# A two-layer hybrid decoder trunk: the last layer on its output's columns alone, token squares summed by GpSimd, unread matmuls ahead of the ranking

## Chip, cores and metric

The kernel runs on one core of a Trainium2 chip. The time is that of the device for one launch, in microseconds, median of three runs. Weights and activations lie in HBM, laid out by the host; everything else happens in one program with an instruction stream for each engine and semaphores between them.

## The reference

The input has 256 tokens of width 1024; 16 learned meta tokens are put ahead of them, so both layers work on 272. Each layer is

```python
h = h + hybrid_mixer(rmsnorm(h, norm_mix[l]), ...)      # mLSTM and a short convolution side by side
h = h + hier_moe(rmsnorm(h, norm_ffn[l]), ...)
...
return rmsnorm(h, norm_final)[:, N_META:]
```

In the mixer one projection gives q, k, v, two gate rows, the mLSTM's output gate and four convolution streams. Per head (4, key width 128, value width 256) a query weighs all keys up to its own position by a decay; the result is divided by the larger of |den| and a floor exp(-m), normed over its head, scaled and gated. The convolution branch is `sigmoid(g_c) * (cb * conv3(cc * cx))` and reaches two positions back. Both are added and go through one output projection. The expert part takes for each token the best of 4 groups and the best two of its 4 experts (16 experts, SwiGLU, inner width 256), weighted by softmaxes. Only the last 256 tokens of the last layer are returned; of its first 16 positions the keys and values are needed by others, and of two of them the convolution's input.

## The kernel before

Activations lie as (128 rows of features) x (8 blocks k) x (272 tokens), `h_t` and `norm_buf`. The host cuts the mixer's weights into tiles of 128 outputs: per head 14 (Q, K, two each of V, GM, CX, CC, CB, GC), 56 in all, and 8 (`m`) for the output projection. A tile arrives as float32 in a ring of seven; ScalarE makes its float16 part `w_hi` (L583), VectorE the rest `w_lo` (L855), and TensorE multiplies three times for each of 8 k, `three()` (L1386 to L1388), in 24 matmuls whose moving side is all 272 tokens. Tiles alternate between two PSUM banks `acc`, and TensorE waits until tile n-2 was read.

All orders are written out by hand, one instruction stream for each engine. Between the tiles of a head TensorE does the head's own work: turning v (L1666), scores (L1674, three key blocks of 128, 128 and 16 tokens, causal widths 272, 144 and 16), the numerator `num` (L1683: for query tile t the key blocks s <= t), and turning the normed result `hm` (L1690, tiles of 128, 128 and 16 tokens for each of two halves v). Between them ScalarE squares and scales hm, VectorE computes the `stat` rows and the convolution (L1134 to L1191), and GpSimd one power for each head (L567). At a layer's start `decay_arguments` turns `a_floor` (L1409) and then waits for VectorE's `g_parts` before L1414.

Behind the projection's tiles m stands `turn_h(l, k)`: router logits (L1427), the mean of squares for each token (L1434: ScalarE squares `h_t` into `norm_buf[k]`, L731, and TensorE multiplies by a column of 1/1024, once for each k and token tile) and the transposes of `h_t` to token rows (L1445). Its token tiles are `TILE_AT[l]`, starts 0, 128 and 144: three, the last overlapping. After k = 7 ScalarE and VectorE rank the experts (L1253 to L1274, `sel`), TensorE counts positions (L1721, L1725), VectorE marks slots (L927), and the early gather (L1742) and `gather` (L1485) collect each expert's 64 slots: per k one matmul of 256 slots for every part of `token_parts(l)`, five with three tiles and four with two. A quad of four experts is then: gate and up (L1559), `turn_hid` (L1530), `down` (L1543) of pair 0, `gather` side 0 for the next quad, `down` of pair 1 behind VectorE's split of its weights (L922), gather side 1, `turn_slots` (L1510, L1518) and `combine` (L1452), where VectorE adds to `h_t` (L1005). At the end TensorE takes the mean square (L1381), VectorE scales (L888) and eight DMAs store.

`keep_clock(n)` (L1420) issues n float32 matmuls into `acc[1]` that nobody reads: 7 at the start, 8 ahead of each layer. A float32 matmul shows as two records in the trace, a transpose as one.

Of the kernel before, what the change touches and what calls it, by code (L numbers as in the profile page):

```python
# [31 lines left out]
ALU = mybir.AluOpType  # L32
# [3 lines left out]
P = 128  # L36
DEPTH = 2
# [25 lines left out]
FIRST = [0] * DEPTH  # L63
# [7 lines left out]

X_SCALE = 8.0
# [24 lines left out]
DENSE = HEADS * PER_HEAD + KT  # L97
RING = 7
# [62 lines left out]
def build(nc, h_in, params, norm_final, dense_w, moe_w, out):  # L161
    with ExitStack() as ctx:
# [35 lines left out]
        a_col = sb("a_col", [P, TT, GROWS])  # L198
# [123 lines left out]
        sq_tok_ready = sem("sq_tok_ready")  # L322
        ms_tok_ready = sem("ms_tok_ready")
# [205 lines left out]
        def _(pool):  # L529
# [27 lines left out]
            for l in range(DEPTH):  # L557
                for i, h in enumerate(DECAY_ORDER):
                    pool.wait_ge(decay_ready, (l * HEADS + i + 1) * TT)
                    for s in range(TT):  # L560
# [3 lines left out]
                            .then_inc(decay_masked, 1)  # L564
                for h in range(HEADS):
                    pool.wait_ge(var_ready, l * HEADS + h + 1)
                    pool.tensor_tensor(stat[:, 4, :], stat[:, 3, :], half[:, :], ALU.pow).then_inc(pow_ready, 1)  # L567
# [3 lines left out]
        def _(act):  # L571
# [13 lines left out]
            def rms(i):  # L585

                act.wait_ge(ms_ready, i + 1)
                act.activation(rstd[:, :], misc[:, 0:T], ACT.Ln, bias=eps[:, 0:1]).then_inc(ln_ready, 1)
                act.wait_ge(ln_ready, i + 1)
                act.activation(rstd[:, :], rstd[:, :], ACT.Exp, scale=-0.5).then_inc(rstd_ready, 1)  # L590
# [18 lines left out]
            def head(l, h):  # L609
# [3 lines left out]
                for i in range(PER_HEAD):  # L613
# [9 lines left out]
                    if i == CC0:  # L623
                        act.wait_ge(num_ready, hd + 1)
                        for t in range(TT):
                            act.activation(hm[:, t, :], num[:, t, 0:DV], ACT.Square,
                                           accum_out=ssq[:, t:t + 1]).then_inc(ssq_ready, 1)
                        act.activation(den[:, :], num[:, :, DV], ACT.Copy).then_inc(ssq_ready, 1)
                    if i == CB0:
                        act.wait_ge(f_ready, hd + 1)  # L630
                        for t in range(TT):
                            act.activation(hm[:, t, :], num[:, t, 0:DV], ACT.Copy,  # L632
                                           scale=stat[:, 5, t:t + 1]).then_inc(hm_ready, 1)
                    if i in (GM0, GM0 + 1, CX0, CX0 + 1, GC0, GC0 + 1):
# [7 lines left out]
                        act.activation(dst[:, i % 2, :], acc[i % 2][:, 0:T], func, scale=UNSCALE)\  # L642
# [22 lines left out]
            def spill_rounds(l, first, last):  # L665

                with act.Fori(first, last) as rd:
                    with act.Fori(0, QUADS) as q:
# [28 lines left out]
                        for k in range(KT):  # L697
                            ins = act.activation(norm_buf[:, k, :], h_t[:, k, :], ACT.Square)
# [11 lines left out]
            for l in range(DEPTH):  # L710
# [98 lines left out]
                for k in range(KT):  # L809
                    act.wait_ge(h_added, ((l + 1) * QUADS - 1) * KT + k + 1)  # L810
                    act.activation(norm_buf[:, k, :], h_t[:, k, :], ACT.Square).then_inc(sq_ready, 1)
# [12 lines left out]
        def _(dve):  # L824
# [54 lines left out]
            def norm(i, gain, l=None):  # L879
# [7 lines left out]
                for k in range(KT):  # L887
                    dve.scalar_tensor_tensor(norm_buf[:, k, :], h_t[:, k, :], gain[:, k:k + 1], rstd[:, :],  # L888
# [92 lines left out]
            def take_back():  # L981

                return dve.tensor_copy(back[:, :, :],
                                       misc_h[:, BACK_AT:BACK_AT + 2 * T].rearrange("p (a t) -> p a t", a=2))
# [19 lines left out]
            def add_expert(m):  # L1004
# [849 lines left out]
```

## Time and profile before

| what | value |
|---|---|
| three runs | 748.53, 744.25, 746.09 us, median 746.09 |
| profiled execution | 748.47 us, span 746.40 us |
| TensorE busy | 705.8 us (95%) |
| VectorE, ScalarE, GpSimd busy | 458.4, 335.7, 16.9 us |
| mean granted TensorE clock | 0.971 |
| DMA | 171 MB, 229 GB/s over the span |

Busy shares are unions over time, while the durations of single matmuls overlap: dense matmuls last 280 ns each, but start closer together. The distance of starts is what one costs. PE is TensorE, PEld its weight loads, DVE VectorE, ACT ScalarE, POOL GpSimd.

### The profile page before, as it was taken

Reading aid. Unit: us, or ns where it says so; the run is one execution under the profiler, and the core shown is the slowest. Engines: PE = TensorE matmul, PEld = TensorE weight load, DVE = VectorE, ACT = ScalarE, POOL = GpSimd, SP = SyncE. Lnnn points to the kernel's source line nnn. Section 1 sums busy time; section 2 is a strip of 40 time slices with the busy share of each in tenths; the row PEclk is TensorE's granted clock in tenths of the full one; section 3 lists DMA queues with packets and bytes.
Section 4 is the critical chain, followed back from the end, with each engine's and each line's share of the span. In section 5 each row is a group of like instructions: output and inputs, shape, how many; then the busy total and the mean of one; then the engine's idle time right before and its main releaser. Section 6 shows DMA issues by size and latency. Waiting matters only on the chain.

```text
span 746.4 us, 13223 instructions
## 1 busy us (share of the span) xinstructions
PE 705.8 (95%) x5374; PEld 504.1 (68%) x5374; DVE 458.4 (61%) x844; ACT 335.7 (45%) x581; POOL 16.9 (2%) x53
## 2 busy tenths in 40 slices
PE   8999999999997999999769999999999979999984
PEld 5788888888786464554447888888888954554533
DVE  6757466573744676767557674846656356767754
ACT  6464344444512572563636434434436134563642
POOL 2100000000000000000001000000000000000000
PEclk8999999999998999999989999999999989999997
DMA  8448849384420599996514495884835009999911
GB/s 301 148 139 315 303 161 392 104 324 149 144 83 1 184 408 409 409 408 258 179 59 133 153 381 180 305 304 149 292 108 188 12 1 346 409 408 409 405 52 57
DMA packets 48160, 171.15 MB, mean 229 GB/s; under 512 B 5472, under 2 KB 6496, under 8 KB 48096
## 3 DMA queue, kind: packets, MB, share of 16 engines
q1 hardware_dynamic: 48096, 170.26, 61.6%
q8 instruction: 45, 0.74, 0.4%
q14 instruction: 19, 0.16, 0.1%
HBM read 169.19 MB, written 1.05 MB: 228 GB/s over the span
## 4 chain that ended last, share of the span: by engine, by line
PE 85%; DVE 8%; ACT 4%; issue 2%; DVEq 0%; POOL 0%; ACTq 0%; POOLq 0%
PE acc L1386 15%; PE acc L1559 15%; PE acc L1387 15%; PE acc L1388 15%; PE num L1452 4%; PE num L1683 3%; PE num L1543 3%; DVE raw L922 3%; PE misc L1381 2%; PE acc L1543 2%; PE misc L1434 1%; PE misc L1427 1%; PE b_s L1485 1%; PE b_t L1485 1%; ACT norm_buf L651 1%
## 5 line engine op out<-in xcount | busy, mean ns | idle before, releaser
L1386 PE MATMUL acc<-x_parts,w_hi 128*128 128x272 f16 x896 | 250.7, 280 | 0.3
L1388 PE MATMUL acc<-x_parts,w_lo 128*128 128x272 f16 x896 | 250.4, 280 | 0.0
L1387 PE MATMUL acc<-x_parts,w_hi 128*128 128x272 f16 x896 | 250.4, 280 | 0.0
L855 DVE SCALAR_TENSOR_TENSOR w_lo<-raw,w_hi 128x1024 f16<-128x1024 f32 x128 | 154.6, 1219 | 38.5 <-ACT w_hi L583 38.4
L583 ACT ACTIVATE w_hi<-raw 128x1024 f16<-128x1024 f32 x128 | 130.0, 1053 | 30.3 <-DMA raw<-dense_w 30.2
L1559 PE MATMUL acc<-m_raw,x_parts 128*64 128x512 f32 x512 | 113.8, 596 | 0.0
L1386 PEld LDWEIGHTS acc<-x_parts,w_hi 128*128 128x128 f16 x896 | 88.1, 98 | 22.8 <-issue 6.6
L1388 PEld LDWEIGHTS acc<-x_parts,w_lo 128*128 128x128 f16 x896 | 87.8, 98 | 16.3
L1387 PEld LDWEIGHTS acc<-x_parts,w_hi 128*128 128x128 f16 x896 | 87.7, 98 | 15.4
L1559 PEld LDWEIGHTS acc<-m_raw,x_parts 128*64 128x64 f32 x512 | 35.1, 137 | 66.2 <-issue 65.4
L1005 DVE TENSOR_TENSOR h_t<-num,h_t 128x272 f32<-128x272 f32 x64 | 26.8, 439 | 23.4 <-PE num L1452 22.7
L922 DVE SCALAR_TENSOR_TENSOR raw<-raw,norm_buf 128x1024 f16<-128x1024 f32 x32 | 37.7, 1220 | 4.7 <-ACT norm_buf L651 4.7
L1386 PE MATMUL acc<-y_hi,w_hi 128*128 128x272 f16 x128 | 36.4, 284 | 1.1 <-issue 1.1
L922 DVE SCALAR_TENSOR_TENSOR w_lo<-m_raw,w_hi 128x1024 f16<-128x1024 f32 x32 | 37.0, 1217 | 0.0
L1388 PE MATMUL acc<-y_hi,w_lo 128*128 128x272 f16 x128 | 36.3, 284 | 0.0
L1387 PE MATMUL acc<-y_lo,w_hi 128*128 128x272 f16 x128 | 36.3, 284 | 0.0
L1134 DVE SCALAR_TENSOR_TENSOR u<-acc,scratch 128x272 f32<-128x272 f32 x16 | 7.0, 438 | 46.9 <-PE acc L1388 46.9
L1452 PE MATMUL num<-v_flat,y_hi 128*128 128x272 f16 x128 | 32.2, 288 | 3.3 <-DVE y_lo L1001 2.5
L632 ACT ACTIVATE v_flat<-num,stat 128x256 f32<-128x256 f32 x24 | 9.6, 471 | 56.2 <-DVE stat L1172 56.2
L781 ACT ACTIVATE sig_m<-acc,slot_gate 128x256 f32<-128x256 f32 x16 | 7.6, 473 | 58.8 <-PE acc L1559 58.8
L1452 PE MATMUL num<-v_flat,y_lo 128*128 128x272 f16 x128 | 31.9, 286 | 0.0
L651 ACT ACTIVATE norm_buf<-raw 128x1024 f16<-128x1024 f32 x32 | 31.9, 1047 | 0.0
(250 smaller groups left out, 904.0 us busy)
## 6 DMA issues: line engine op xcount, KB each, us to landing
m_raw<-moe_w SPq DMA_DIRECT2D x160, 512.0 KB, 10.4
raw<-dense_w SPq DMA_DIRECT2D x128, 512.0 KB, 4.6
raw<-moe_w SPq DMA_DIRECT2D x32, 512.0 KB, 15.1
h_t<-h_in SPq DMA_DIRECT2D x4, 272.0 KB, 3.7
out_t<-norm_buf SPq DMA_DIRECT2D x8, 128.0 KB, 2.0
prm_all<-params SPq DMA_DIRECT2D x1, 293.0 KB, 5.4
fin_gain<-norm_final SPq DMA_DIRECT2D x1, 4.0 KB, 4.0
```

Of the source, the lines that this page charges most:

```text
L583: act.activation(w_hi[:, slot, :], raw[:, raw_slot(n), :], ACT.Copy, scale=W_SCALE).then_inc(hi_done, 1)
L651: act.activation(down_hi[p][:, i, :], down_slot(p, i), ACT.Copy, scale=W_SCALE)\
L855: dve.scalar_tensor_tensor(w_lo[:, slot, :], raw[:, raw_slot(n), :], W_SCALE, w_hi[:, slot, :], ALU.mult, ALU.subtract).then_inc(lo_done, 1)
L922: dve.scalar_tensor_tensor(down_lo[p][:, i, :], down_slot(p, i), W_SCALE, down_hi[p][:, i, :], ALU.mult, ALU.subtract).then_inc(down_split, 1)
L1005: return dve.tensor_tensor(h_t[:, m, :], num[:, (m + 2) % 3, 0:T], h_t[:, m, :], ALU.add)
L1386: pe.matmul(dst, hi, rhi, start=first, stop=False)
L1387: pe.matmul(dst, hi, rlo, start=False, stop=False)
L1388: return pe.matmul(dst, lo, rhi, start=False, stop=last)
L1452: mm = pe.matmul(num[:, (m + 2) % 3, 0:T], part[:, p, m * P:(m + 1) * P], back[:, p, :], start=(p == 0 and part is ys_hi), stop=(p == 1 an ...
L1543: mm = pe.matmul(y_ps(p, dh)[rows, :], hid_part[:, p, f, rows], w[:, f * 2 + e, dh * 512:(dh + 1) * 512], start=(f == 0 and part == 0), st ...
L1559: mm = pe.matmul(acc[p][e * SLOTS:(e + 1) * SLOTS, :], xg[:, k, at:at + SLOTS], gu_slot(p, kp * 2 + e)[:, k % 2 * 512:(k % 2 + 1) * 512], ...
L1683: mm = pe.matmul(num[:, t, 0:DV + 1], s_w[0:T_SIZE[s], s, t * P:(t + 1) * P], v_n[0:T_SIZE[s], s, :], start=(s == 0), stop=(s == t))
```

## The change

`FIRST` gives the first token of each layer's own output: 0 in layer 0, 16 in the last layer. From it follow two token tiles (`TILE_AT[1]` = 16, 144) instead of three, and slices: `wanted` for each projection tile (272 columns for K and V, 258 for CX and CC, 256 else), `kept` for what is added to `h_t`, `causal` for scores, `normed` for the final norm. Query tiles of the last layer start at 16 and 144, so the floor's columns are turned once more at these starts.

In both layers the squares of k = 1 to 6 are added onto those of k = 0 by GpSimd, and TensorE takes the mean over tokens only in `turn_h(l, 7)`: of the sum, then of k = 7. `keep_clock(6)` is new after `turn_h(l, 7)` in both layers, and ahead of layer 0 it is 2 instead of 8. The rest of the diff puts the same slices into the other operations, among them `combine`, `take_back` and the rounds for overfull experts, which the inputs don't reach.

```diff
-FIRST = [0] * DEPTH
+FIRST = [0] * (DEPTH - 1) + [N_META]
 TILE_AT = [R_START if first == 0 else list(range(first, T, P)) for first in FIRST]
+Q_TILES = [(T_START, T_SIZE) if first == 0 else (TILE_AT[l], [P] * len(TILE_AT[l])) for l, first in enumerate(FIRST)]
...
+def wanted(l, i):
+    if i in (K, V0, V0 + 1):
+        return slice(0, T)
+    if i in (CX0, CX0 + 1, CC0, CC0 + 1):
+        return slice(max(FIRST[l] - (CONV_K - 1), 0), T)
+    return slice(FIRST[l], T)
+def kept(l):
+    return slice(FIRST[l], T)
+def normed(i):
+    return slice(0 if i < DEPTH else N_META, T)
+def q_tiles_before(l, h):
+    return sum(HEADS * len(Q_TILES[i][0]) for i in range(l)) + h * len(Q_TILES[l][0])
+def causal(l, s):
+    first = max(FIRST[l], T_START[s])
+    return slice(first, T), slice(CAUSAL_AT[s] + first - T_START[s], CAUSAL_AT[s] + CAUSAL_W[s])
...
# GpSimd
-                    pool.tensor_tensor(stat[:, 4, :], stat[:, 3, :], half[:, :], ALU.pow).then_inc(pow_ready, 1)
+                    pool.tensor_tensor(stat[:, 4, 0:q_tiles], stat[:, 3, 0:q_tiles], half[:, 0:q_tiles], ALU.pow).then_inc(pow_ready, 1)
+                for k in range(1, KT - 1):
+                    pool.wait_ge(sq_tok_ready, l * KT + k + 1)
+                    if k > 1:
+                        pool.wait_ge(sq_summed, l * (KT - 2) + k - 1)
+                    pool.tensor_tensor(norm_buf[:, 0, kept(l)], norm_buf[:, 0, kept(l)], norm_buf[:, k, kept(l)], ALU.add)\
+                        .then_inc(sq_summed, 1)
...
# ScalarE (rms and the squares of the norms likewise with normed(i))
-                    act.activation(norm_buf[:, k, :], h_t[:, k, :], ACT.Square).then_inc(sq_tok_ready, 1)
+                    act.activation(norm_buf[:, k, kept(l)], h_t[:, k, kept(l)], ACT.Square).then_inc(sq_tok_ready, 1)
...
# VectorE (the other operations of a head likewise with mine = kept(l), stat_of(i), causal(l, s))
-                return dve.tensor_tensor(h_t[:, m, :], num[:, (m + 2) % 3, 0:T], h_t[:, m, :], ALU.add)
+                return dve.tensor_tensor(h_t[:, m, kept(l)], num[:, (m + 2) % 3, kept(l)], h_t[:, m, kept(l)], ALU.add)
...
# TensorE
-                return three(acc[n % 2][:, 0:T], w_hi[:, slot, cols], w_lo[:, slot, cols], rhi[:, k, :], rlo[:, k, :],
+                at = wanted(l, n % PER_HEAD if n < HEADS * PER_HEAD else None)
+                return three(acc[n % 2][:, at], w_hi[:, slot, cols], w_lo[:, slot, cols], rhi[:, k, at], rlo[:, k, at],
                              k == 0, k == KT - 1)
...
-                for t in range(TT):
-                    mm = pe.transpose(misc[:, t * P:(t + 1) * P], a_floor[:, t * P:(t + 1) * P], ident[:, :])
+                blocks = [t * P for t in range(TT)] + (Q_TILES[l][0] if FIRST[l] else [])
+                for i, at in enumerate(blocks):
+                    mm = pe.transpose(misc[:, i * GROWS:(i + 1) * GROWS], a_floor[0:GROWS, at:at + P],
+                                      ident[0:GROWS, 0:GROWS])
...
-                pe.wait_ge(sq_tok_ready, l * KT + k + 1)
-                for t, at in enumerate(TILE_AT[l]):
-                    mm = pe.matmul(misc[:, MS_AT + t:MS_AT + t + 1], norm_buf[:, k, at:at + P], mean[:, 0:1],
-                                   start=False, stop=(k == KT - 1), skip_group_check=True)
                 if k == KT - 1:
+                    pe.wait_ge(sq_summed, (l + 1) * (KT - 2))
+                    for t, at in enumerate(TILE_AT[l]):
+                        pe.matmul(misc[:, MS_AT + t:MS_AT + t + 1], norm_buf[:, 0, at:at + P], mean[:, 0:1],
+                                  start=False, stop=False, skip_group_check=True)
+                    pe.wait_ge(sq_tok_ready, (l + 1) * KT)
+                    for t, at in enumerate(TILE_AT[l]):
+                        mm = pe.matmul(misc[:, MS_AT + t:MS_AT + t + 1], norm_buf[:, KT - 1, at:at + P], mean[:, 0:1],
+                                       start=False, stop=True, skip_group_check=True)
                     mm.then_inc(ms_tok_ready, 1)
...
-                keep_clock(8)
+                keep_clock(8 if l else 2)
...
-                            for t in range(TT):
-                                for s in range(t + 1):
-                                    mm = pe.matmul(num[:, t, 0:DV + 1], s_w[0:T_SIZE[s], s, t * P:(t + 1) * P],
-                                                   v_n[0:T_SIZE[s], s, :], start=(s == 0), stop=(s == t))
+                            for t, at in enumerate(Q_TILES[l][0]):
+                                key_blocks = [s for s in range(TT) if T_START[s] < at + P and T_START[s] < T]
+                                for s in key_blocks:
+                                    mm = pe.matmul(num[:, t, 0:DV + 1], s_w[0:T_SIZE[s], s, at:at + P],
+                                                   v_n[0:T_SIZE[s], s, :], start=(s == 0), stop=(s == key_blocks[-1]))
...
-                                for t in range(TT):
-                                    mm = pe.transpose(bank[:, t * P:t * P + T_SIZE[t]],
-                                                      hm[0:T_SIZE[t], t, v * P:(v + 1) * P],
-                                                      ident[0:T_SIZE[t], 0:T_SIZE[t]])
+                                for t, (at, n) in enumerate(zip(*Q_TILES[l])):
+                                    mm = pe.transpose(bank[:, at:at + n], hm[0:n, t, v * P:(v + 1) * P], ident[0:n, 0:n])
...
                 turn_h(l, KT - 1)
+                keep_clock(6)
```

## Rows read from the trace of the kernel before

**Rows 1.** Page, part 4: shares of the chain that ended last, by engine
```profile
PE 85%; DVE 8%; ACT 4%; issue 2%; DVEq 0%; POOL 0%; ACTq 0%; POOLq 0%
```

**Rows 2.** Stages of layer 1: length, busy (count) by engine, PEclk, DMA share, GB/s
```profile
382.00:566.00 184.00, 182.87 (x1496) 149.80 (x1496) 111.04 (x187) 79.98 (x138) 6.20 (x16) 1.00 0.60 213
566.00:601.00 35.00, 34.36 (x303) 30.26 (x300) 14.93 (x22) 12.24 (x20) 0.00 (x0) 1.00 0.18 57
...
614.00:726.00 112.00, 108.60 (x751) 52.51 (x750) 75.21 (x129) 55.15 (x90) 0.00 (x0) 1.00 0.86 338
726.00:746.00 20.00, 10.53 (x56) 6.42 (x50) 8.35 (x19) 6.56 (x13) 0.00 (x0) 0.78 0.16 53
```

**Rows 3.** Timeline of PE in the heads: start, length (us), what, count
```profile
518.29 0.54 PE L1690 MATMUL b_s<-ident,v_flat 128*128 128x128 f32 x3
...
519.29 0.29 PE L1386 MATMUL acc<-x_parts,w_hi 128*128 128x272 f16 x1
...
549.77 0.28 PE L1386 MATMUL acc<-x_parts,w_hi 128*128 128x272 f16 x1
...
550.81 0.28 PE L1386 MATMUL acc<-x_parts,w_hi 128*128 128x272 f16 x1
```

**Rows 4.** The chain that ended last, in pieces: start, us, what (head 2)
```profile
501.65 2.80 PE num L1683 x12
```

**Rows 5.** The same, behind an output projection tile
```profile
575.66 0.58 PE misc L1427 x6
576.24 0.65 PE misc L1434 x6
576.89 0.39 PE num L1445 x3
```

**Rows 6.** The chain and one timeline row of PE, at the ranking
```profile
605.15 0.66 DVE scratch L1267
...
606.31 0.20 PE L1721 MATMUL misc<-sel,before 128*128 128x16 f16 x1 [3.00 <-DVE sel L1274]
...
607.75 1.04 PE acc L1742 x4
...
610.96 0.85 ACT x_parts L661 x2
```

**Rows 7.** The chain in the second quad of the experts
```profile
663.54 2.37 DVE raw L922 x2
...
668.64 1.09 PE b_t L1485 x10
669.73 0.28 PE misc L1510 x12
670.01 0.36 PE misc L1518 x6
...
671.40 0.45 DVE h_t L1005
```

**Rows 8.** Short stretches, columns as in rows 2
```profile
208.00:211.40 3.40, 3.40 (x34) 3.35 (x32) 1.76 (x3) 0.43 (x1) 0.00 (x0) 1.00 0.84 260
211.40:214.80 3.40, 3.40 (x17) 2.44 (x17) 0.00 (x0) 0.00 (x0) 0.00 (x0) 0.50 0.10 39
...
603.90:607.30 3.40, 0.41 (x9) 0.32 (x9) 2.87 (x12) 0.06 (x1) 0.00 (x0) 0.51 0.01 2
607.30:610.70 3.40, 2.94 (x14) 2.10 (x15) 3.10 (x14) 0.00 (x0) 0.00 (x0) 0.50 0.00 0
...
712.00:714.00 2.00, 2.00 (x12) 0.57 (x8) 0.54 (x2) 0.00 (x0) 0.00 (x0) 1.00 0.03 12
```

**Rows 9.** Groups: line, engine, operation, shapes, count | busy us, mean ns | idle before
```profile
L855 DVE SCALAR_TENSOR_TENSOR w_lo<-raw,w_hi 128x1024 f16<-128x1024 f32 x128 | 154.6, 1219 | 38.5 <-ACT w_hi L583 38.4
...
L567 POOL TENSOR_TENSOR stat<-stat,half 128x3 f32<-128x3 f32 x8 | 6.8, 852 | 299.3 <-DVE stat L1162 299.3
...
L562 POOL TENSOR_SCALAR_AFFINE_SELECT norm_buf<-norm_buf 128x128 f32<-128x128 f32 x16 | 4.4, 293 | 240.9 <-ACT norm_buf L606 240.3
```

More of the change, by code:

```diff
@@ L697, in spill_rounds @@
                         for k in range(KT):
-                            ins = act.activation(norm_buf[:, k, :], h_t[:, k, :], ACT.Square)
+                            ins = act.activation(norm_buf[:, k, normed(l + 1)], h_t[:, k, normed(l + 1)], ACT.Square)
                         ins.then_inc(spill_step, 1)
@@ L810, in _ @@
                     act.wait_ge(h_added, ((l + 1) * QUADS - 1) * KT + k + 1)
-                    act.activation(norm_buf[:, k, :], h_t[:, k, :], ACT.Square).then_inc(sq_ready, 1)
+                    act.activation(norm_buf[:, k, normed(l + 1)], h_t[:, k, normed(l + 1)], ACT.Square).then_inc(sq_ready, 1)
                     if k == 2 and l + 1 < DEPTH:
@@ L887, in norm @@
                 for k in range(KT):
-                    dve.scalar_tensor_tensor(norm_buf[:, k, :], h_t[:, k, :], gain[:, k:k + 1], rstd[:, :],
+                    dve.scalar_tensor_tensor(norm_buf[:, k, normed(i)], h_t[:, k, normed(i)], gain[:, k:k + 1], rstd[:, normed(i)],
                                              ALU.mult, ALU.mult).then_inc(x_ready, 1)
@@ L979, in take_slot_gates, with take_back @@
                     slot_gates(e).then_inc(slot_gate_ready, 1)
-            def take_back():
-                return dve.tensor_copy(back[:, :, :],
-                                       misc_h[:, BACK_AT:BACK_AT + 2 * T].rearrange("p (a t) -> p a t", a=2))
+            def take_back(l):
+                return dve.tensor_copy(back[:, :, kept(l)],
+                                       misc_h[:, BACK_AT:BACK_AT + 2 * T].rearrange("p (a t) -> p a t", a=2)[:, :, kept(l)])
             def silu(p):
@@ L1056, in spill_rounds @@
                             spill_wait(dve, it, 31 + 2 * m)
-                            dve.tensor_tensor(h_t[:, m, :], num[:, 0, 0:T], h_t[:, m, :], ALU.add)\
+                            dve.tensor_tensor(h_t[:, m, kept(l)], num[:, 0, kept(l)], h_t[:, m, kept(l)], ALU.add)\
                                .then_inc(spill_step, 1)
@@ L1380, in mean_square @@
                 pe.wait_ge(sq_ready, i * KT + k + 1)
-                mm = pe.matmul(misc[:, 0:T], mean[:, :], norm_buf[:, k, :], start=(k == 0), stop=(k == KT - 1))
+                mm = pe.matmul(misc[:, normed(i)], mean[:, :], norm_buf[:, k, normed(i)], start=(k == 0), stop=(k == KT - 1))
                 if k == KT - 1:
@@ L1448, in turn_h, with combine_pair @@
                         mm.then_inc(h_turned, 1)
-            def combine_pair(m, p):
+            def combine_pair(l, m, p):
                 for part in (ys_hi, ys_lo):
-                    mm = pe.matmul(num[:, (m + 2) % 3, 0:T], part[:, p, m * P:(m + 1) * P], back[:, p, :],
+                    mm = pe.matmul(num[:, (m + 2) % 3, kept(l)], part[:, p, m * P:(m + 1) * P], back[:, p, kept(l)],
                                    start=(p == 0 and part is ys_hi), stop=(p == 1 and part is ys_lo))
@@ L1608, in spill_rounds @@
                                 for part in (ys_hi, ys_lo):
-                                    mm = pe.matmul(num[:, 0, 0:T], part[:, p, bass.ds(m * P, P)], back[:, p, :],
+                                    mm = pe.matmul(num[:, 0, kept(l)], part[:, p, bass.ds(m * P, P)], back[:, p, kept(l)],
                                                    start=(p == 0 and part is ys_hi), stop=(p == 1 and part is ys_lo))
@@ L1613, in spill_rounds @@
                         for k in range(KT):
-                            mm = pe.matmul(misc[:, 0:T], mean[:, :], norm_buf[:, k, :], start=(k == 0),
+                            mm = pe.matmul(misc[:, normed(l + 1)], mean[:, :], norm_buf[:, k, normed(l + 1)], start=(k == 0),
                                            stop=(k == KT - 1))
```

111 lines of the change are left out of this document (61 added, 50 removed).

## The prediction

> **What bounds the kernel now.** I read four views. The chain that ended last comes first: TensorE holds 85% of it, VectorE 8%, ScalarE 4% [rows 1]. The stage table says where: in the second layer TensorE is busy for 182.87 of 184 us in the heads, 34.36 of 35 in the output projection and 108.60 of 112 in the experts, while VectorE is busy for 111, 15 and 75 us of the same stretches; only the end, 726 to 746, is a chain over all engines [rows 2]. So work taken from TensorE in the first three stages comes off the time, except just ahead of a wait that keeps its own date. The chain in single pieces, with the timeline beside it, shows the price of each piece and where those waits are [rows 3 to 7]. DMA isn't the bound: from 712 on it moves nothing [rows 8], and TensorE keeps working on landed weights for another 14 us [rows 2].
>
> The sum is made against the profiled execution, 748.47 us (span 746.40 and 2.07 around it), 2.4 above the median of 746.09.
>
> **Second layer, heads.** Nine dense matmuls of 272 columns take 550.81 - 549.77 = 1.04 us, 115.6 ns each [rows 3]; matmuls of 256 columns take 1.09/10 = 109 ns [rows 7]. That is 6.6 ns for 16 columns, 5.8 for 14. Each head has 14 tiles of 24 matmuls: Q and two each of GM, CB and GC lose 16 columns, CX and CC 14, K and V nothing. Four heads: 672 x 6.6 ns + 384 x 5.8 ns = 4.4 + 2.2 = 6.7 us. The numerator is 12 records in 2.80 us [rows 4] (a float32 matmul is two records). Two query tiles meet 2 + 3 key blocks, before 1 + 2 + 3, so 10 records: 2 x 0.233 x 4 heads = 1.9. Turning hm takes 519.29 - 518.29 = 1.00 us for six transposes, two of them of 16 tokens only [rows 3]; afterwards it is four full ones at 0.39/3 = 0.13 [rows 5], 0.52 us: 4 x 0.48 = 1.9. Scores lose 16 float32 columns, 0.03 a head, 0.1. Of the sum, 10.6, I drop 0.2 for the first head's Q tile, because the decay arguments behind it wait for VectorE. **10.4 us.** ScalarE and VectorE lose a third of their work on hm and its statistics as well, so what they must deliver (w_lo at 1.22 us a tile [rows 9] under tiles of still 2.6 us) stays ahead.
>
> **Second layer, output projection.** Eight tiles, 192 x 6.6 ns = 1.3 us. Behind each tile but the last stand the router logits (6 records, 0.58 us), the token squares (6 records, 0.65) and transposes (0.13 each) [rows 5]. Squares go for k = 0 to 6, logits fall to 4 records, eight transposes go: 7 x (0.65 + 0.19) + 8 x 0.13 = 6.9. **8.2 us.** For k = 7 there are 4 logit records and 4 + 4 square records instead of 6 + 6: nothing. Cover: VectorE's and ScalarE's 15 and 12 us in a stage that shrinks to 27 [rows 2].
>
> **Second layer, ranking and first gather.** After the squares comes a chain of small VectorE operations on token tiles, two tiles instead of three. The longest, the reduction at 605.15, takes 0.66 us [rows 6]; a third less data may save 0.2 there and as much in all the others, 0.4 by estimate. The early gather holds 14 matmuls between 607.75 and ScalarE's first copy at 610.96, 0.23 us each at half clock [rows 6]; 12 remain: 0.45. The other half of the gather falls from 20 to 16: 4 x 0.109 = 0.44. **1.3 us.**
>
> **Second layer, experts.** Turning the slots is 18 short records in 0.28 + 0.36 us [rows 7], 12 afterwards: 0.21 x 4 = 0.85. The second side of the gather saves 0.44 in three quads, 1.3. The combination is 32 matmuls a quad, 6.6 ns each: 0.84. The first side saves nothing: behind it the down projection waits for VectorE's split (2.37 us, until 665.91) [rows 7], whose date comes from the hidden activations turned before the gather; the 0.44 x 3 becomes a longer wait. **3.0 us** (none to 4.3). The wait for h_t [rows 7] follows the pair it needs and moves with it. The last chain, from 726 on, works on 6% fewer columns, part of it on transfers and fixed costs: **0.4** (0 to 1).
>
> **First layer.** Columns stay. Squares go for seven k: 7 x 0.65 = 4.55. The last one doubles, 12 records for 6, and stands on the ranking's path: -0.65. **3.9 us.**
>
> **GpSimd's sum** runs beside the projection. No row has such an add. From below, its affine select of 128 columns takes 0.293 us, 0.62 for 272 by length; from above, a power of 3 columns takes 0.852 us [rows 9], 77 by length. I take 0.6 to 0.9, as the select has the nearer size; one add comes with each output tile, 4 us apart, and all but the last square are there well before 601. It costs nothing. By the Trainium skill, page "GPSIMD Engine Reference", section 3.1, an elementwise add with two inputs takes about 2.6 cycles an element, an estimate of 0.6 us here; by it the sum is the same. The same page says in section 1 that GpSimd shares SBUF interfaces with VectorE instructions that have two SBUF inputs, as w_lo's has; were VectorE held for each add, it would still have the cover of rows 2.
>
> **The clock.** Between 211.4 and 214.8 the granted clock is half (1.2 GHz) with TensorE busy throughout; the 3.4 us before held two rounds of logits and squares, nearly all of them tiny matmuls [rows 8]. With the squares gone these rounds are shorter by 40%: I count this dip out, **1.7 us** (0 to 1.7). Around both rankings it falls as well, at 603.9 after TensorE's wait has begun, and the first gather runs at half until 610.7, 3 us of work that takes 1.5 at 2.4 GHz [rows 8]. Six unread matmuls (12 records, 1.3 us at full clock, 2.6 at half) lie in a wait of 3.0 us [rows 6], so they delay nothing, even in the second layer where it is 0.4 shorter. Whether they keep the clock depends on where the ranking falls against its changes: 0 to 3.0 us for both layers, I take **1.0**, since the rest of the wait stays empty. Six fewer at the start stand in a wait for the norm: 0, within 1.7 either way if the clock changes there. The narrower a_floor transposes stand ahead of a wait: 0.
>
> **Sum:** 10.4 + 8.2 + 1.3 + 3.0 + 0.4 + 3.9 + 1.7 + 1.0 = 29.9, 748.5 - 29.9 = 718.6. If the median run hasn't the dip at 211, it is 746.1 - 28.2 = 717.9. I say **718.0**.
>
> **Rivals.** *The waits take over.* In the experts stage the slots and second-side savings could end in the wait for the down outputs' low parts, and in the projection VectorE or ScalarE could become late. For it: 0.44 a quad is lost that way already. Against it: the busy shares of rows 2. Price: the 3.0 of the experts and some 1.5 of the projection: 722.5.
>
> *Fewer columns don't shorten a matmul in proportion.* Each dense matmul has its own weight load. For it: only two widths are in the trace, and the 256 ones belong to another stage. Against it: they do run at 109 ns, each with a load of its own. Price: two thirds of the 8.0 us of dense columns, 5.4: 723.5. The Trainium skill, page "TensorE: Matmul & The Clock Gate", section "Back-to-back issue gap", gives for streams of weight load and matmul 81 ns at 128 columns and 131 at 512, an eighth of a nanosecond a column; by that rule the columns save 2.5 us instead of 8.0. Rows 3 and 7 speak against it.
>
> *The unread matmuls hold the clock in both rankings,* and the end sees no dip either: 3.0 instead of 1.0 and 1 more: 715.
>
> *Slower than before: GpSimd's sum is late.* In both layers the last squares' matmuls wait for six adds in a row. The squares of k = 1 to 6 come over 24 us, so it decides from 4 us an add, and the whole gain is gone at 6.5 us an add (2 x (6 x 6.5 - 24) = 30): from there over 748. Only the length rule from the power operation (77 us) gives such a price. *The change doesn't act:* small parts of it could, the column cut can't, as it stands in the instructions themselves.
>
> **Chances.** Forecast 0.66 (715.5 to 720.5), clock held 0.10, waits 0.12, columns 0.05, a mix of smaller misses beyond 724 or below 713 0.05, GpSimd late 0.02. Range 713 to 724. Over 0.5% faster 0.97, within 0.5% (about what this kernel's measurement can tell from none) 0.01, slower 0.02.
>
> **What would show it.** Heads' stage in the second layer 10 us shorter, 109 ns a dense matmul; turn-hm 0.5; pieces behind a projection tile 1.6 -> 0.7 (second layer) and 1.0 (first); no dip near 211; first-side gather followed by a wait longer by 0.4; GpSimd adds under 1 us, done before 600; the ranking of the first layer later by 0.65 after its last tile. I am wrong if heads gain under 8 us, or if TensorE waits in the projection.

## The result, and the profile after

The changed kernel takes 712.36 us (median of 4 runs, 711.54 to 713.64) against 746.17 for the kernel before (744.25 to 748.53), a ratio of 0.955 with an interval of 0.952 to 0.958. The profiled execution took 713.64 us with a span of 711.9; the profiled one of before took 748.47 and 746.4. It is faster, as forecast, but by 34.8 us between the two profiled executions instead of 29.9, and the median lies 0.6 below the range.

First the stages of the second layer in the changed kernel, in the same columns as [rows 2]: stretch and length, busy time of PE, PEld, DVE, ACT and POOL, granted clock, DMA share, GB/s. The stretches begin and end at the same pieces of work as there.

```profile
371.30:546.30 175.00, 173.00 (x1477) 147.37 (x1477) 112.55 (x195) 79.50 (x131) 5.60 (x16) 0.99 0.63 222
546.30:572.80 26.50, 25.98 (x240) 23.23 (x237) 13.94 (x20) 11.15 (x18) 6.21 (x6) 1.00 0.27 89
584.40:693.60 109.20, 104.46 (x703) 49.33 (x702) 72.07 (x121) 54.46 (x90) 0.00 (x0) 1.00 0.87 347
693.60:711.90 18.30, 8.47 (x56) 5.56 (x50) 8.11 (x19) 6.42 (x13) 0.00 (x0) 0.86 0.18 59
```

The heads fell from 184 to 175 us, the projection from 35 to 26.5, the experts from 112 to 109.2, and TensorE is as full in each as it was. The heads' clock is 0.99: a stretch at 1.2 GHz at their very start is in it, which the kernel before had ahead of them (below).

The chain of waits of the changed kernel, behind one output projection tile (compare [rows 5]), and the numerator of a head (compare [rows 4]); columns are start, length and what:

```profile
559.34 0.36 PE misc L1483 x4
559.70 0.26 PE num L1505 x2
...
486.59 2.37 PE num L1744 x10
```

Pieces behind a tile: 0.36 + 0.26 = 0.62 instead of 0.58 + 0.65 + 0.39 = 1.62. The timeline of PE at the turning of hm and around it (compare [rows 3]):

```profile
502.04 0.38 PE L1751 MATMUL b_s<-ident,v_flat 128*128 128x128 f32 x2
502.25 0.38 PE L1751 MATMUL b_t<-ident,v_flat 128*128 128x128 f32 x2
502.47 0.27 PE L1439 MATMUL acc<-x_parts,w_hi 128*128 128x256 f16 x1
...
536.67 0.27 PE L1441 MATMUL acc<-x_parts,w_lo 128*128 128x256 f16 x1
...
538.63 0.27 PE L1441 MATMUL acc<-x_parts,w_lo 128*128 128x256 f16 x1
```

Turning hm takes 502.47 - 502.04 = 0.43 us instead of 1.00. Between the last two lines 18 matmuls begin: 1.96/18 = 109 ns each. So the columns came off in proportion.

GpSimd's adds, from the groups of instructions on POOL (busy us and mean ns; 12 of them), stand in the profile of the changed kernel like this:

```profile
L608 POOL TENSOR_TENSOR norm_buf<-norm_buf 128x272 f32<-128x272 f32 (+1 forms) x12 | 12.6, 1047 | 53.4 <-ACT norm_buf L775 53.4
```

The 12 starts lie between 206.4 and 570.0 us, six of them in each layer's projection. The median of 1.19 us hides two kinds. Two adds of the first layer, with what VectorE does at the first of them:

```profile
212.48 1.22 DVE L899 SCALAR_TENSOR_TENSOR w_lo<-raw,w_hi 128x1024 f16<-128x1024 f32 x1
213.11 1.21 POOL L608 TENSOR_TENSOR norm_buf<-norm_buf 128x272 f32<-128x272 f32 x1 [3.47 <-ACT norm_buf L775]
...
220.56 0.76 POOL L608 TENSOR_TENSOR norm_buf<-norm_buf 128x272 f32<-128x272 f32 x1 [2.52 <-ACT norm_buf L775]
```

The first four adds of each layer begin in the middle of a VectorE split of this form, with two inputs from SBUF, and take 1.19 to 1.21 us; the last two of each layer meet none, at most one that reads PSUM and SBUF (L1257), and take 0.73 to 0.77. The split itself takes 1.22 us either way. POOL always waits for ScalarE's squares, and PE waits for POOL only at the very start (1.1 us, for its constants), never for an add.

The place where the profile shows something that the prediction doesn't have is the boundary of the two layers. The chain of waits of the kernel before, from the last mean-square matmul on ("issue" is time in which the engine waited for nothing that the profile shows):

```profile
372.59 0.73 PE misc L1381 x2
373.32 5.64 issue
378.96 3.53 PE acc L1420 x16
382.49 0.22 PE misc L1386
```

and of the changed kernel:

```profile
365.61 0.72 PE misc L1434 x2
366.34 1.25 issue
367.58 2.05 PE acc L1476 x16
369.64 0.22 PE misc L1439
369.86 2.01 issue
371.87 0.28 PE misc L1440
```

From the end of the mean squares to the gates' first matmul it was 9.2 us and is 3.3, to the second one 5.5. The instructions are the same in both: the jump over the spill rounds, eight unread matmuls (16 records), the gates. What differs is where they lie in TensorE's code. In both, TensorE is held up until about 5.5 us behind the mean squares (5.64 and 5.53): the kernel before stands idle until then, the changed one runs its unread matmuls and one more inside that time. The jump has records of its own, one for each layer (shortest, median and longest ns, starts of the first and the last), first of the kernel before, then of the changed one:

```profile
L1781 PEldq COMPARE_BRANCH  x2: 347/2570/4792, 374.1 to 739.0; - x2
...
L1841 PEldq COMPARE_BRANCH  x2: 327/348/368, 367.2 to 704.6; - x2
```

The first layer's jump, at 374.1, takes 4.79 us in the kernel before and 0.37 in the changed one.

Stage by stage, from the starts of the same matmuls in the two timelines (us saved):

| stretch | forecast | first pair of traces | later traces |
|---|---|---|---|
| start to the first head's last tile, layer 1 | 0 | 1.2 | 0 |
| output projection, layer 1 | 4.55 + 1.7 | 6.36 | 4.68 without a dip in the kernel before |
| ranking, layer 1 | -0.65 | -0.67 | -0.67 |
| first gather, layer 1 | part of 1.0 | 0.1 | 1.5 to 1.7 |
| last gate-up matmul of layer 1 to the last tile of layer 2's first head | 2.4 | 4.35 | 5.7 |
| the other three heads | 8.0 | 8.16 | 8.16 |
| output projection, layer 2 | 8.2 | 8.7 | 8.7 without a dip |
| ranking and first gather, layer 2 | 1.3 + part of 1.0 | 1.4 | 2.4 |
| experts, layer 2 | 3.0 | 2.8 | 2.8 |
| end, behind the last gate-up matmul | 0.4 | 2.1 | 0.1 to 1.9 |

(Layer 1 and 2 are the first and the second.)

### The profile page after: what moved, and what is told of

Its sections match the earlier page's. It is cut to its first block, busy times and chain, and to the rows that moved or that the text cites. A ratio compares the mean times of both kernels' runs of the same rounds, so it can differ in the third digit from the quotient of the medians.

```text
span 711.9 us, 12893 instructions
## 1 busy us (share of the span) xinstructions
PE 674.3 (95%) x5212; PEld 484.8 (68%) x5212; DVE 450.3 (63%) x832; ACT 330.9 (46%) x566; POOL 28.8 (4%) x65
## 4 chain that ended last, share of the span: by engine, by line
PE 85%; DVE 8%; ACT 4%; issue 2%; DVEq 0%; POOL 0%; ACTq 0%; POOLq 0%
PE acc L1619 16%; PE acc L1439 16%; PE acc L1440 15%; PE acc L1441 15%; PE num L1512 4%; PE num L1603 3%; PE num L1744 3%; DVE raw L966 3%; PE misc L1434 2%; PE acc L1603 2%; PE b_s L1545 1%; ACT norm_buf L695 1%; DVE w_lo L899 1%; PE misc L1483 1%; PE b_t L1545 1%
## 5 line engine op out<-in xcount | busy, mean ns | idle before, releaser
L1439 PE MATMUL acc<-x_parts,w_hi 128*128 128x272 f16 (+2 forms) x896 | 248.5, 277 | 0.7 <-ACT sig_m L686 0.6
L1440 PE MATMUL acc<-x_parts,w_hi 128*128 128x272 f16 (+2 forms) x896 | 248.3, 277 | 0.0
L1441 PE MATMUL acc<-x_parts,w_lo 128*128 128x272 f16 (+2 forms) x896 | 248.2, 277 | 0.0
L899 DVE SCALAR_TENSOR_TENSOR w_lo<-raw,w_hi 128x1024 f16<-128x1024 f32 x128 | 154.7, 1219 | 38.1 <-ACT w_hi L625 37.9
L1049 DVE TENSOR_TENSOR h_t<-num,h_t 128x272 f32<-128x272 f32 (+1 forms) x64 | 26.2, 430 | 19.4 <-PE num L1512 18.8
L1439 PE MATMUL acc<-y_hi,w_hi 128*128 128x272 f16 (+1 forms) x128 | 35.3, 276 | 1.1 <-issue 1.1
L1441 PE MATMUL acc<-y_hi,w_lo 128*128 128x272 f16 (+1 forms) x128 | 35.3, 276 | 0.0
L1440 PE MATMUL acc<-y_lo,w_hi 128*128 128x272 f16 (+1 forms) x128 | 35.3, 276 | 0.0
L1187 DVE SCALAR_TENSOR_TENSOR u<-acc,scratch 128x272 f32<-128x272 f32 (+1 forms) x16 | 6.9, 431 | 44.1 <-PE acc L1441 44.1
L1512 PE MATMUL num<-v_flat,y_hi 128*128 128x272 f16 (+1 forms) x128 | 30.9, 282 | 3.3 <-DVE y_lo L1045 2.5
L695 ACT ACTIVATE w_hi<-m_raw 128x1024 f16<-128x1024 f32 x32 | 31.1, 1054 | 0.0
```

Of the source, the lines that this page charges most:

```text
L695: act.activation(down_hi[p][:, i, :], down_slot(p, i), ACT.Copy, scale=W_SCALE)\
L899: dve.scalar_tensor_tensor(w_lo[:, slot, :], raw[:, raw_slot(n), :], W_SCALE, w_hi[:, slot, :], ALU.mult, ALU.subtract).then_inc(lo_done, 1)
L1049: return dve.tensor_tensor(h_t[:, m, kept(l)], num[:, (m + 2) % 3, kept(l)], h_t[:, m, kept(l)], ALU.add)
L1439: pe.matmul(dst, hi, rhi, start=first, stop=False)
L1440: pe.matmul(dst, hi, rlo, start=False, stop=False)
L1441: return pe.matmul(dst, lo, rhi, start=False, stop=last)
```

## The experiments

Two theories for the boundary. **A:** the idle time is the fetching of instructions behind the jump, set by where the code lies. **B:** it is less work, or the chance of one execution. Each kernel below is compared with the kernel before, run beside it. Two traces of one kernel differ by where the clock's half stretches fall, so shorter differences are read stage by stage.

**Both kernels again** (no edit).

> The kernel before, once more. At the layer boundary its first trace shows TensorE idle for 5.64 us after the last matmul of layer one (372.59 + 0.73), then the eight unread matmuls in 3.53 us at half clock. Theory A (the idle time is the fetching of instructions behind the jump over the spill rounds, set by where the code lies): the same 5.6 us, within 0.4, and again about 9.2 us from the last matmul to the end of the unread ones. Theory B (chance of one execution): another length, anywhere between 1 and 6 us. The clock: the half-clock stretches at 211 and 730 and the second half-clock stretch at the start (to 20.3) come again if they belong to the kernel; if they belong to the moment at which the chip looks, some of them are gone in this trace.

> The changed kernel, once more. Theory A: idle time at the layer boundary 1.25 + 2.01 us as in its first trace, the unread matmuls 2.05 us between the two pieces. Theory B: another split and sum. No half clock near 211 and near 730 if their absence belongs to the kernel.

746.62 and 711.84 us. Idle time at the boundary of the kernel before: 5.63 us. In the changed kernel the first piece is 1.20. It belongs to the kernel, not to the execution. The clock is another matter. The second trace of before, in the stretches of [rows 8], and one more:

```profile
208.00:211.40 3.40, 3.40 (x32) 3.22 (x32) 0.79 (x1) 0.12 (x1) 0.00 (x0) 1.00 0.55 186
211.40:214.80 3.40, 3.40 (x33) 3.12 (x31) 1.56 (x2) 0.43 (x1) 0.00 (x0) 1.00 0.00 0
574.80:578.20 3.40, 3.40 (x18) 2.58 (x18) 0.00 (x0) 0.00 (x0) 0.00 (x0) 0.51 0.24 96
```

The dip at 211 isn't there; there is one at 575 instead, in the second layer's projection, among the same thin matmuls. So each of the two traces of before has one dip of 1.7 us (the projection takes 26.5 instead of 24.9) in one of the two projections. No trace of the changed kernel has one, nor any with GpSimd's sum. Of the three other traces with the squares' matmuls below, two have one and one has none. The end is the other way round: the changed kernel's second trace has a stretch at half clock there, as before has, and takes 28.34 us from the last gate-up matmul to the end (before 28.45; its first trace 26.43). So the 2.1 us that the first pair shows at the end, and the 1.2 at the start (62.1 before, 62.5 after, in this pair), don't belong to the change in every execution. At the end it isn't chance alone: four of the seven traces of the changed kernel and its variants take 26.4 to 26.8 us there, and none of the seven others less than 27.1.

**The column cut alone.** Without GpSimd's sum, unread matmuls as before:

```diff
-                keep_clock(8 if l else 2)
+                keep_clock(8)
...
-                keep_clock(6)
...
-                    pe.wait_ge(sq_summed, (l + 1) * (KT - 2))
...
+                pe.wait_ge(sq_tok_ready, l * KT + k + 1)
+                for t, at in enumerate(TILE_AT[l]):
+                    mm = pe.matmul(misc[:, MS_AT + t:MS_AT + t + 1], norm_buf[:, k, at:at + P], mean[:, 0:1],
```

> The column cut alone: the second layer computes only the columns that its output needs, the token squares are summed by matmuls for every k as before, the unread matmuls are where they were before (eight at each layer's start, none in the ranking). By the sums of the prediction: heads 10.4, projection 1.3 dense + 1.3 logits + 1.0 transposes + 1.5 squares = 5.2, ranking 1.3, experts 3.0, end 0.4, together 20.3; with the smaller gain that the first comparison shows in the first head, 18.5. So 746.1 - 19 = 727, ratio 0.975. Theory A for the layer boundary: its TensorE code up to the jump is that of the kernel before, so the idle time is 5.6 us there and nothing is gained. Theory B, or that the cut itself brought the 3.65 us: shorter. The dip near 211 stays.

**GpSimd's sum alone,** all columns: the kernel before with the POOL loop of the diff and the matmuls at k = KT - 1.

> GpSimd's sum alone: all columns in both layers, unread matmuls as before. By the prediction: seven times 0.65 less 0.65 in each layer = 7.8, and 1.7 for the dip near 211: 9.5, so 746.1 - 9.5 = 736.6, ratio 0.987. Theory A: the first layer's TensorE code is shorter by 18 matmuls, as in the changed kernel, so the boundary shows that kernel's 1.25 + 2.01 us of idle time and unread matmuls of 2.05, another 3.7 us: 733, ratio 0.982. Theory B: 736.6 on average. Each GpSimd add under 1 us.

Columns: 725.18 us, ratio 0.971 (0.969 to 0.974), 21 us, as the sum of the prediction has it (20.3). Idle time at the boundary 5.26 us: nothing gained there, though the second layer's work is the smaller one. Sum alone: 732.17 us, 0.981 (0.979 to 0.984), 14 us, of which the prediction explains 9.5 (with the dip's 1.7). Its first layer loses 4.68 us in the projection (24.88 to 20.20) and pays 0.67 in the ranking, the second the same. Of the rest, 3.3 to 3.7 us lie from the last gate-up matmul to the first head's last tile (74.6 instead of 77.8 and 78.2). Its chain of waits there:

```profile
365.99 1.25 issue
367.24 2.05 PE acc L1428 x16
...
369.51 2.04 issue
```

That is the changed kernel's picture, in a kernel whose code ahead of the jump is shorter by the same 18 matmuls. So the cut isn't what brought it. 21 + 14 = 35, and the whole change gave 33.8 us in its first runs and 36.0 in those below, so the two parts add up.

**Code that never runs.** Twelve unread matmuls at the end of the first layer's spill rounds, which are jumped over:

```diff
                 with pe.If(last > first):
                     spill_rounds(l, first, last)
+                    if l == 0:
+                        keep_clock(12)
```

> The changed kernel, timed beside the next three: 712.3, ratio 0.955. Its traces so far show 0.1 and 1.5 us less for the first layer's early gather than the kernel before, with the clock's half stretch in one place or another, so its trace may differ by that again.

> The changed kernel with twelve unread matmuls at the end of the first layer's spill rounds, code that is jumped over and never runs: what TensorE executes is the same, only the place of what follows the jump moves by 48 instructions. Theory A (fetching): in the changed kernel some 35 instructions behind the jump are at hand and the rest must be fetched (the load for line 1440 is issued at 369.58, its matmul starts at 371.87, with its x_lo done at 369.30); moved by 48, none is at hand, and the boundary looks as in the kernel before: 5.3 to 5.7 us of idle time after the last mean-square matmul, the unread ones behind it. First dense matmul 2.5 to 4 us later relative to the last gate-up matmul, time 715 to 716, ratio 0.959. Theory B (the boundary's gain came from less work or from chance): no change, 712.3.

The changed kernel beside it: 710.33 us (0.953, 0.950 to 0.956). With the dead code: 715.49 us (0.959, 0.957 to 0.961), 5 us slower, though not one executed instruction differs. In the traces, 3.7 us of that lie from the last gate-up matmul to the first dense one (30.27 instead of 26.54), as forecast, and 1.6 at the end, by the clock. The chain of the padded kernel:

```profile
365.48 5.42 issue
370.89 3.60 PE acc L1476 x16
374.49 0.22 PE misc L1439
```

It is the picture of the kernel before, to 0.2 us. B falls.

The DMA records say what TensorE is held up for. In each of the fourteen traces a transfer of the instruction queue starts 2.9 to 3.4 us after the end of these mean squares and takes 1.0 to 1.1 us (at 376.5 in the kernel before, 369.4 in the changed one, 368.5 in the padded one; the DMA view of 376.4 to 377.6 of the kernel before has this one transfer, and that of 373.3 to 376.4 none). In the eleven traces in which TensorE stands idle at that time, it goes on 5.2 to 5.9 us after the mean squares, whichever way the idle time is split. The jump's own record takes 4.4 to 4.8 us in the five traces with a single idle piece of over 5 us, and 0.36 to 0.37 in the nine others. So the fetch isn't shorter in the changed kernel; the unread matmuls run while it is under way, at full clock in 2.05 us, instead of behind it in 3.53 at half clock.

**The kernel before with its code moved.** It loses the fifteen unread matmuls ahead of its first layer:

```diff
-            keep_clock(7)
...
-                keep_clock(8)
+                keep_clock(8 if l else 0)
```

> The kernel before without its fifteen unread matmuls ahead of the first layer, 60 instructions less ahead of the jump. Theory A: in the kernel before the code behind the jump begins in a block that isn't at hand; 72 instructions less brought the changed kernel's picture (1.25 us, unread matmuls, 2 us), and 60 less bring nearly the same, with some 23 instructions at hand: from the last gate-up matmul to the first dense one 27 to 28.5 instead of 30 us, 2 to 3 us faster in that place. At the start it may lose up to 1.7 by the clock: 743 to 746, and the boundary in its trace decides. Theory B (less work in the projection was the cause): 30 us at the boundary as before.

```profile
371.06 1.23 issue
372.29 1.49 PE acc L1420 x11
373.78 3.17 issue
376.95 1.23 PE acc L1420 x5
378.17 0.34 PE misc L1386
```

The idle time splits as A says, and where it says: 11 records, each a weight load and a matmul, run before the second piece, 22 instructions where 23 were expected to be at hand. The cut falls into the middle of eight identical matmuls that wait for nothing. The time doesn't gain: 746.94 us, ratio 1.001 (0.999 to 1.003). In its trace the way from the last gate-up matmul to the first dense one takes 28.8 us instead of 29.5 to 30.5, but the clock is at half from 376.4 to 383.2, into the first head, which takes 49.62 us instead of 47.74 to 48.37. The 2 to 3 us forecast for that place didn't come.

**The unread matmuls.** Out of the rankings of the changed kernel:

```diff
-                keep_clock(6)
```

> The changed kernel without the six unread matmuls in the two waits for the ranking. The prediction's 1.0: 713.3 (to 714.9 if they are worth 1.5 in each layer, 712.3 if they bring nothing). Theory A on the boundary adds an effect the other way: the code ahead of the jump is 24 instructions shorter, so 24 more instructions behind the jump are at hand before the fetch, and up to 1 us of matmuls moves ahead of the stall at 369.6.

711.18 us, 0.953 (0.951 to 0.955): no difference, out of two that cancel. Against the changed kernel's third trace, the first layer takes 8.41 instead of 6.27 us from the last position matmul to the first gate-up one, the second 6.95 instead of 5.57: in this pair of traces the unread matmuls are worth 3.5 us. Against the changed kernel's first trace (7.6 and 6.7 by the same ends) it would be 1.1. But the code ahead of the jump is 24 instructions shorter, and the way from the last gate-up matmul to the first head's last tile falls from 72.15 to 68.75 us: the second idle piece (1.74 in the third trace) is gone, and so is the half clock from 358.0 to 361.4.

```profile
366.75 1.24 issue
367.99 2.05 PE acc L1476 x16
370.05 0.22 PE misc L1439
370.50 0.21 PE acc L1439
```

Away from the start of the second layer:

```diff
-                keep_clock(8 if l else 2)
+                keep_clock(0 if l else 2)
```

> The changed kernel without the eight unread matmuls at the start of the second layer. Theory A: they fill 32 of the 35 instructions at hand behind the jump. Without them these are the gates' and the first dense tile's matmuls, limited by x_lo, one k in 0.78 us from 369.3: two to three steps of k can run before the fetch lands near 371.9, 1 to 2 us earlier through the first tile; 711. Rival (they keep the clock): the idle time from 366.3 to 369.3 brings the half clock, and the second layer starts at half speed for one more stretch: 1 to 1.7 us slower, 713.5. Both at once: no difference.

712.45 us, 0.953 (0.951 to 0.956): no difference. The way to the first dense matmul falls from 26.5 to 24.9 us, and the first head takes 47.75 instead of 45.61, at half clock from 367.9 to 374.7. Both theories hold in this pair of traces, one cost for the other; the changed kernel's second trace, which has all its unread matmuls, splits its 72.15 us into 25.1 and 47.1, so the sizes are not settled.

On the kernel before, alone:

```diff
-                keep_clock(8)
+                keep_clock(8 if l else 2)
...
                 turn_h(l, KT - 1)
+                keep_clock(6)
```

> The third part alone on the kernel before: two unread matmuls instead of eight ahead of the first layer, six in each ranking's wait. As many instructions ahead of the jump as before, so by theory A the boundary keeps its 5.6 us. The prediction's 1.0; the kernel without them lost 2.1 us in the first layer's and 1.4 in the second layer's early gather in one trace each, so up to 3.5: 743 to 745, ratio 0.996 to 0.999.

745.59 us, ratio 1.000 (0.998 to 1.002): nothing. In its trace the early gather of the first layer falls between two speeds: the first line takes 0.61 us, the rest 1.28 as at half clock.

```profile
239.04 0.61 PE acc L1743 x4
...
240.23 1.28 PE acc L1743 x6
```

And with GpSimd's sum, all columns (the two edits above and the sum):

> GpSimd's sum and the unread matmuls of the rankings together, all columns in both layers: the changed kernel without the column cut. The traces so far: from the last position matmul to the first gate-up one the kernel before takes 7.7 us in the first layer and 7.7 in the second, the kernel with the unread matmuls alone 7.4 and 7.7, with GpSimd's sum alone 7.7 and 7.7, the changed kernel 6.3 and 5.6 (where the cut brings 0.9). Theory C (the unread matmuls keep the clock only where the thin matmuls of the squares are gone from the time ahead of the ranking): 6.3 and 6.5 here, 2.6 less than with the sum alone, 729.5, ratio 0.978. Rival (they bring nothing, or the cut is what lets them work in the second layer): 6.3 and 7.7, or 7.7 twice, 731 to 732.2, ratio 0.981. The boundary as in the changed kernel (same code ahead of the jump): 26.8 us from the last gate-up to the first dense matmul.

734.51 us (730.38 to 735.40), 0.984 (0.981 to 0.986). Its trace has 6.3 us in the first layer, as theory C wants, and 7.4 in the second, as the rival wants; the time isn't better than with the sum alone. The trace is of one of the two quick executions (731.12; three others took 734.5 to 735.4), so it doesn't show what the others have more. In the first layer the early gather runs at full clock:

```profile
236.47 0.61 PE acc L1755 x4
...
237.52 0.67 PE acc L1755 x6
```

So traces with both edits show the first layer's gather wholly at full clock, and the kernel before with the unread matmuls does not, but no time confirms that one needs the other. This stays open.

**A version that uses it.** Unread matmuls twice as wide and half as many, none ahead of the first layer:

```diff
+            def keep_wide(n):
+                for _ in range(n):
+                    pe.matmul(acc[1][:, 0:256], mean[:, :], h_t[:, 0, 0:256], start=True, stop=True, skip_group_check=True)
...
-                keep_clock(8 if l else 2)
+                if l:
+                    keep_wide(4)
...
-                keep_clock(6)
+                keep_wide(3)
```

> A candidate. The changed kernel with its unread matmuls made twice as wide and half as many (three of 256 columns in each ranking wait for six of 128, four of 256 at the start of the second layer for eight), and without the two ahead of the first layer. TensorE streams as many unread columns, but the code ahead of the jump is 20 instructions shorter, and 16 fewer of those at hand behind it are unread matmuls. Theory A: the unread ones and the first dense tile's matmuls run before the code behind them is needed, as in the kernel without the ranking's unread matmuls, where the way from the last gate-up matmul to the second layer's first dense one fell from 26.5 to 23.0 us, and the rankings keep what that kernel lost there (first layer 2.1, second 1.4): 708, ratio 0.949. Rival: only one of the two, 711, ratio 0.953.

```profile
365.49 1.24 issue
366.73 1.99 PE acc L1481 x8
368.72 0.22 PE misc L1439
369.17 0.21 PE acc L1439
```

709.27 us (707.88 to 711.13), ratio 0.951 (0.948 to 0.954). The second idle piece is gone here too, the first layer's ranking keeps its full clock, the second's trace has one half stretch. The mean of its five times is 709.1, that of the ten of the changed kernel in these runs 711.7: 2.5 us less, with intervals of the ratios that overlap and the runs on different chips: a gain isn't shown. Width, number and the place of the code changed together here, so no run tells them apart.

## Why the prediction was right, and where it was wrong

The direction and the main terms held, the size didn't: the step that failed is that the sum had no term for the layer boundary at all. From the last gate-up matmul to the first head's last tile it forecast 2.4 us, and the traces show 4.35 and 5.7. The prediction listed as path only the stages in which TensorE is busy, and the 2% of "issue" in the chain [rows 1] were never opened: 5.64 us of them lay in one piece, with 3.53 us of unread matmuls at half clock behind it. The padded kernel and the shortened one show that its length is set by where the code behind the jump lies, and GpSimd's sum moved that code. The Trainium skill, page "Runtime: NRT & Kernel Launch", section "Instruction fetch mechanics", says that code comes in blocks of 16 KiB and that a taken branch to a target that isn't at hand waits for a transfer of its block. The traces agree: the page of the profile lists 45 transfers of the instruction queue with 0.74 MB, 16 KB each, and two of them fall in the 8 us from 374 to 382 of the kernel before, the first of them while TensorE stands idle, none in the 24 us ahead of them. The DMA view of those 8 us (queue, packets, MB, share of the 16 engines):

```profile
q8 instruction: 2, 0.03, 1.6%
```

*Heads, 10.4.* Right for three of them: 2.72 us each, 8.16. A matmul of 256 columns takes 109 ns, turning hm 0.43, the numerator 2.37. The first head gives 2.1 at full clock (45.61 against 47.74 with the sum alone), not 2.4: behind its Q tile VectorE's chain for the decay arguments probably sets the time a bit more than I dropped for it; no run tests that. In the first pair it shows only 0.70, since the half clock that before had ahead of the first dense matmul falls behind it.

*Projection, 8.2 and 3.9.* 8.7 in the second layer; in the first 4.68 for 4.55, and -0.67 for -0.65. In the second layer's projection PE waits 0.5 us altogether.

*GpSimd.* Hidden, as costed. Beside no VectorE split an add takes 0.76 us for 272 columns, inside my 0.6 to 0.9, and 0.73 for 256. What I didn't cost is the meeting with the split, which two adds in three have: 1.21 us, outside my size, and between my bounds. By the Trainium skill's page "GPSIMD Engine Reference", section 3.1, it would be an estimated 0.6 us, as quoted above; the measurement decides. It is GpSimd that is held in such a meeting, not VectorE, whose w_lo splits take 1219 ns on average in both kernels. At 4 us apart it changes nothing.

*Ranking and gather, 1.3; experts, 3.0.* 1.4 and 2.8. The first side of the gather saved nothing: the wait behind it for VectorE's split is longer, 0.65 instead of 0.21 in the second quad of the changed kernel's timeline, the 0.4 forecast.

```profile
635.29 0.62 PE L1603 MATMUL acc<-norm_buf,scratch 128*64 128x512 f16 x4 [0.65 <-DVE raw L966]
```

*The dip at 211, 1.7.* Right in substance, though its place isn't fixed: both traces of the kernel before have one such dip, in the one projection or the other, the changed kernel none. The shortened kernel, which has the same thin matmuls, has none either, so the gain isn't there in every execution.

*Unread matmuls, 1.0.* Mis-sized both ways. In the first pair they brought 0.1 in the first layer; against the third trace, taking them out costs 3.5 us in the rankings, and gives 3.4 back at the boundary.

*End, 0.4.* 0.1 in one pair and 2.1 in another, by the clock, which is luck as far as the sum goes. The rest of the excess in the first pair is that and the start's 1.2.

Of the rivals, the column rule, the waits and a late GpSimd are out by the rows above. "The unread matmuls hold the clock in both rankings" gives 715, and its mechanism is nearest to the third trace, but it isn't what made the median: with the boundary's gain (5.7 instead of 2.4, 3.3 us) 718.0 becomes 714.7, and the rankings, which give 3.9 to 4.1 us in the later traces where the sum had 2.3, cover most of the rest. That DMA moves nothing from 712 on is read a little too strongly, as the row has 12 GB/s there; no term rests on it.

## What to carry over

Open every "issue" piece of the chain that is longer than a microsecond before summing, above all behind a jump: there the count of instructions ahead of it and behind it is part of the cost, and an edit that only shortens code elsewhere can move it by microseconds. Test such a stall by adding code that never runs, and ask what can run while the fetch is under way. Count a clock dip as belonging to a stage only when a second trace shows it there. Look at the single durations behind a median: the adds here are of two kinds.

## What the runs showed of the hardware

The idle time around the taken jump was 5.3 to 5.6 us where none of the following code was at hand (four kernels), and 1.2 us plus a second piece where some was: 3.17 us after 22 instructions, 1.7 to 2.0 after some 34, none after some 54 or 58, as counted from the edits. The jump itself took 4.4 to 4.8 us in the first case and 0.36 to 0.37 in the second. Where it showed, the second piece ended at the same distance from the last work ahead of the jump, 5.2 to 5.9 us. It can fall between any two instructions, here between two of eight identical matmuls, and between a weight load of the gates and its matmul.

GpSimd's add of 272 float32 columns took 0.76 us alone and 1.21 us when it began in the middle of a VectorE split with two SBUF inputs; VectorE's time didn't change. 16 columns fewer took off 0.02 to 0.04 us.

Turning hm took 1.00 us with four transposes of 128 tokens and two of 16, and 0.43 with four of 128: the short ones are no cheaper than the long ones.

The times of one kernel in one series spread over 1.8 to 6.6 us. In the kernel before the granted clock goes with them (0.971 at 748.96 us, 0.984 at 742.37); in the changed one it does so less clearly (0.985 at 713.74, 0.986 at 710.21).
